# Two-block transformer, all in float32: the token mixing of the second block in a new order, with rotations by exchange of rows and values on column halves of the array

## What was changed

The work of the mixing stays in the same kernel, with the same weights stream (one piece has its columns in another order). What it does:

- **Order.** Stick-breaking scores come right after their dense block. The logs, sums and exponentials of the stick heads run during the next dense blocks; then forgetting, mla and dilated heads follow, each group's softmax with a dense block behind it on TensorE.
- **Norm and output projection.** Each group of four heads is squared, summed and normed by itself. `mixed_rows` multiplies the first 6 of 8 k-tiles by w_out between the dilated scores, and VectorE adds that to x (`rows_begun`); the last 2 k-tiles follow at the end and are added in the LayerNorm's first step.
- **Rotations.** GpSimd starts DMA transfers that copy each half of a head to the other half's partitions in a second buffer; VectorE multiplies by cos and signed sin, and adds (`turn_halves`). The key's rotated channels are turned once, not for four heads.
- **Forget gate.** It is projected with channels on partitions, beside the key's rotated channels; VectorE sums it along the tokens with a scan, and four matmuls with 4 rows add it to the scores. The query's own term is left out, since it cancels in the softmax.
- **Values.** The output of each value matmul has 64 rows, for even heads in rows 0 to 63 of the bank and for odd heads in rows 64 to 127, in turn. The three dilated branches add up in one bank. Scores take even and odd heads in turn, too.

```diff
...
                         pool.dma_start(ln_rows[:, i, :], a[name][l - DEPTH].partition_broadcast(P)).then_inc(norms_in, 16)
+                    pool.wait_ge(sem_kr_raw, l - DEPTH + 1)
+                    for lo, hi in ((64, 80), (80, 64)):
+                        pool.dma_start(prob[lo:lo + 16, 5, :], prob[hi:hi + 16, 4, :]).then_inc(sem_kr_turned, 16)
+                    pool.wait_ge(sem_mla_raw, l - DEPTH + 1)
+                    for lo, hi in ((64, 80), (80, 64)):
+                        pool.dma_start(mq_rot[lo:lo + 16], mq[hi:hi + 16]).then_inc(sem_mq_turned, 16)
+                    for i, (to, of, done) in enumerate(((dq_rot, dq, sem_dq_turned), (dk_rot, dk, sem_dk_turned))):
+                        pool.wait_ge(sem_dil_raw, 2 * (l - DEPTH) + i + 1)
+                        for lo, hi in ((0, 32), (32, 0), (64, 96), (96, 64)):
+                            pool.dma_start(to[lo:lo + 32], of[hi:hi + 32]).then_inc(done, 16)
...
                 tokens(sring, w, 0, 256)
                 channels(sring, w, [256, 384])
                 used()
+
+                def halves(v, at=0):
+                    return lambda h: v[64 * (h % 2):64 * (h % 2) + 64, at + h // 2, :]
+
+                pe.wait_ge(sem_sb_in, c(sem_sb_in))
+                for kt in range(NT):
+                    banks = [sring.fill(pe), sring.fill(pe)]
+                    for h in range(H):
+                        mm(banks[h % 2][:, h // 2 * T:(h // 2 + 1) * T], halves(sbqk, 2)(h)[:, kt * P:(kt + 1) * P],
+                           halves(sbqk)(h), inc=sring.full if h >= 2 else None)
                 w = weights()
                 channels(sring, w, [0, 128])
                 tokens(sring, w, 256, 256)
                 used()
                 w = weights()
-                tokens(vring, w, 0, 4)
-                channels(sring, w, [4, 132, 260])
-                channels(sring, w, [420 - 96], 96)
+                channels(sring, w, [0], 96)
+                channels(sring, w, [96, 224])
+                channels(sring, w, [352])
                 used()
+
+                pe.wait_ge(const_in, 32)
+                pe.wait_ge(param_in, 16 * (l + 1))
+                pe.wait_ge(sem_log_keep, c(sem_log_keep))
+                for kt in range(NT):
+                    for h0 in (0, 2):
+                        heads(vring, lambda h: [(cb("after"), slk[:, kt * 4 + h0 + h, :])]
+                              + ([(ones, slk[:, 4 + h0 + h, :])] if kt == 0 else []), 2, T)
                 pe.wait_ge(sem_lora_squares, c(sem_lora_squares))
                 bank = sring.fill(pe)
                 for i in range(2):
                     mm(bank[:, 0:T], ones, csq[:, i, :], i == 0, i == 1)
                 mm(bank[:, T:2 * T], ones, csq[:, 2, :], inc=sring.full)
 
-                def turned_halves(ring, lo=(0, 128, 256, 384)):
+                def scores(t, q_of, k_of, forget=False):
+
+                    nk = (t + 1) * P
+                    banks = [vring.fill(pe), vring.fill(pe)]
+                    for h0 in (0, 2):
+                        for h in (h0, h0 + 1):
+                            mm(banks[h % 2][:, h0 * P:h0 * P + nk], q_of(h)[:, t * P:(t + 1) * P], k_of(h)[:, 0:nk], True, not forget,
+                               vring.full if h0 and not forget else None)
+                        if forget:
+                            for h in (h0, h0 + 1):
+                                mm(banks[h % 2][:, h0 * P:h0 * P + nk], cb("forget", H)[:, h * P:(h + 1) * P], f_sum[:, 0:nk],
+                                   False, True, vring.full if h0 else None)
+
+                def turn(t, p_of):
+
+                    for kt in range(t + 1):
+                        bank = sring.fill(pe)
+                        for h in range(H):
+                            tr(bank[:, h * P:(h + 1) * P], p_of(h)[:, kt * P:(kt + 1) * P], ident, sring.full if h == H - 1 else None)
+
+                def values(bank, kts, v_of, p_of, n=P, first=True, last=True):
+
+                    for pair in range(2):
+                        for kt in range(kts):
+                            for r in range(2):
+                                h = 2 * pair + r
+                                mm(bank[64 * r:64 * r + 64, pair * n:(pair + 1) * n], v_of(kt)[:, h * 64:(h + 1) * 64], p_of(kt, h),
+                                   first and pair == 0 and kt == 0, last and pair == 1 and kt == kts - 1,
+                                   vring.full if last and h == H - 1 and kt == kts - 1 else None)
+
+                def turned_probs(pT):
+                    return lambda kt, h: pT[:, kt, h * P:(h + 1) * P]
+
+                pT0_ = pT0.unsqueeze(1)
+
+                def group_sums():
+
+                    pe.wait_ge(sem_o_squares_b, c(sem_o_squares_b))
+                    column_sums(sring, group_sq, cb("pair"), 1)
+
+                def unit_values(group, v):
+
+                    for t in range(NT):
+                        pe.wait_ge(sem_probs_ready, c(sem_probs_ready))
+                        turn(t, lambda h: prob[:, 4 * ((2 * group + t) % 3) + h, :])
+                    for t in range(NT):
+                        pe.wait_ge(sem_probs_turned, c(sem_probs_turned))
+                        values(vring.fill(pe), t + 1, lambda kt: v[:, kt, :], turned_probs(pT1 if t else pT0_))
+
+                pe.wait_ge(sem_logf_ready, c(sem_logf_ready))
+                pe.wait_ge(sem_fox_in, c(sem_fox_in))
+                for t in range(NT):
+                    scores(t, halves(foxq), halves(foxk), True)
+
+                def projected_tiles():
 
                     w = weights()
-                    channels(ring, w, lo)
+                    channels(sring, w, [0, 128, 256, 384])
                     used()
 
-                turned_halves(sring)
-
-                pe.wait_ge(const_in, 32)
-                pe.wait_ge(param_in, 16 * (l + 1))
-                pe.wait_ge(sem_logf_ready, c(sem_logf_ready))
-                bank = vring.fill(pe)
-                mm(bank[:, 0:H], cb("upto"), logf[:, 0, :])
-                mm(bank[:, H:2 * H], ones, logf[:, 0, :], True, False)
-                mm(bank[:, H:2 * H], cb("upto"), logf[:, 1, :], False, True, vring.full)
-
...
-                def values(unit):
-                    group, t = divmod(unit, NT)
-                    pe.wait_ge(sem_probs_ready, c(sem_probs_ready))
-                    attention_turn(t, lambda h: prob[:, 4 * (unit % 3) + h, :], ident)
-                    pe.wait_ge(sem_probs_turned, c(sem_probs_turned))
-                    v = foxv if group == 0 else mv
-                    heads(vring, lambda h: [(v[:, kt, (h // 2) * P:(h // 2 + 1) * P], pTb[:, kt, h * P:(h + 1) * P])
-                                            for kt in range(t + 1)])
-
-                scores(0)
...
-                           sring.full if h == h0 + 1 else None)
-                for v in (mq, mk):
-                    pe.wait_ge(sem_mla_raw, c(sem_mla_raw))
-                    for j in (0, 2):
-                        bank = vring.fill(pe)
-                        mm(bank[0:96, :], cb("rot_mla", 96)[:, 0:96],
-                           v[0:96, j:j + 2, :].rearrange("p a b -> p (a b)"), inc=vring.full)
...
-                turned_halves(sring)
-
+                    heads(sring, lambda h: [(wuq[:, k, (h0 + h) * 96:(h0 + h + 1) * 96], cqkv[:, k, :]) for k in range(2)],
+                          2, T, 96)
+                group_sums()
+                unit_values(0, foxv)
+                projected_tiles()
+                group_sums()
                 pe.wait_ge(sem_attention_inputs, c(sem_attention_inputs))
-                scores(2)
-                values(0)
-                turned_halves(sring)
-                scores(3)
-                values(1)
+                for t in range(NT):
+                    scores(t, lambda h: mq[0:96, h, :], lambda h: mk[0:96, h, :])
+                projected_tiles()
+                unit_values(1, mv)
                 w = weights()
                 tokens(sring, w, 0, 512)
                 used()
-                pe.wait_ge(sem_dil_raw, c(sem_dil_raw))
-                for v, unit in ((dq, 2), (dk, 3)):
-                    for j in (0, 2, 4):
-                        bank = vring.fill(pe)
-                        mm(bank, cb("rot64"), v[:, j:j + 2, :].rearrange("p a b -> p (a b)"), inc=vring.full)
-                    values(unit)
+                group_sums()
 
                 def dilated_scores(t, br):
-                    attention_scores(t, halves(dq, 2 * br), halves(dk, 2 * br))
-
-                def dilated_values(t):
-                    p12 = prob if t else prob_0
-                    pe.wait_ge(sem_probs_ready, c(sem_probs_ready))
-                    for br in range(3):
-                        attention_turn(t, lambda h: p12[:, 4 * br + h, :], ident)
-                        pe.wait_ge(sem_probs_turned, c(sem_probs_turned))
```

(246 more changed lines are left out.)

343 lines of the change are left out of this document (136 added, 207 removed).

## The computation

```python
def _mixing(x, w_in, b_forget, g_cq, g_ckv, w_uq, w_ukv, g_head, w_out):
    p_sb, p_fox, p_mla, p_dil = jnp.split(x @ w_in, [...], axis=-1)
    q, k, v = jnp.split(p_sb, 3, axis=-1)
    o_sb = _stick_breaking_attention(...)      # z = q k / 8; log_keep = log_sigmoid(-z) where key < query
                                               # w = exp(log_sigmoid(z) + sum of the later log_keep); w @ v
    q, k, v, f = jnp.split(p_fox, ...)
    log_f = log_sigmoid(f + b_forget)          # c = cumsum(log_f)
    o_fox = _forgetting_attention(...)         # softmax(q k / 8 + c[query] - c[key]) @ v, causal
    c_q, c_kv, k_r = jnp.split(p_mla, ...)
    q = (_rmsnorm(c_q, g_cq) @ w_uq)           # 64 plain + 32 rotated channels a head
    kv = (_rmsnorm(c_kv, g_ckv) @ w_ukv)       # 64 key + 64 value channels a head
    q_rope, k_rope = _rope(q[..., 64:]), _rope(k_r)     # one k_rope for all heads
    o_mla = _mla_attention(...)                # softmax((q_nope k_nope + q_rope k_rope) / sqrt(96)) @ v
    q, k = _rope(...), _rope(...)              # 3 branches x 4 heads x 64 channels
    o_dil = _dilated_attention(...)            # 3 softmaxes over windows, mixed by their log-sums
    o = _rmsnorm(concatenate([o_sb, o_fox, o_mla, o_dil]), g_head)   # for each head
    return o @ w_out

def _rope(x, pos):
    x1, x2 = x[..., :half], x[..., half:]
    return concatenate([x1 * cos - x2 * sin, x2 * cos + x1 * sin])
```

## Where the time went without the edit

| | before |
|---|---|
| median of 3 runs | 2003.62 us (2003.41 to 2004.84) |
| the profiled execution | 2004.43 us, span 2002.6 us |
| TensorE (PE) busy | 1805.4 us, 90% |
| VectorE, ScalarE busy | 607.9 us (30%), 374.8 us (19%) |
| chain that ended last | PE 83%, DVE 9%, ACT 6%, issue 1%, DMA 1% |
| mean granted TensorE clock | 0.941 of full |
| first layer's mixing, 940 to 1150 us | PE busy 169.4 of 210 us, by the sum of ten stretches |
| second layer's mixing, 1500 to 1690 us | PE busy 154.6 of 190 us, by the sum of nine stretches |

### Its profile

One profiled execution on the slowest core, in us unless ns is written; L12 is line 12 of the kernel. 1 busy time (PEld: TensorE's weight loads), 2 busy tenths in 40 slices (PEclk: granted clock), 3 DMA queues, 4 the chain that ended last, 5 costly groups with the idle time before them and its releaser, 6 DMA issues.

```text
span 2002.6 us, 20118 instructions
## 1 busy us (share of the span) xinstructions
PE 1805.4 (90%) x8392; PEld 1258.5 (63%) x8392; DVE 607.9 (30%) x1083; ACT 374.8 (19%) x718; POOL 29.8 (1%) x38
## 2 busy tenths in 40 slices
PE   7999898999999999999997679999898966799997
PEld 5678797856687887858766444444486754444442
DVE  1344631121344621210337341111302274421113
ACT  2221311111223111001224211000102243101001
POOL 0020000000110000000000000000000000000000
PEclk9999898999999898999997879999898978899999
DMA  6332122323242122354131029999831220289995
GB/s 272 126 126 102 67 85 85 126 97 138 87 168 101 68 85 81 130 200 152 58 126 43 0 85 419 421 428 426 369 126 64 84 84 0 85 340 424 427 426 250
DMA packets 26148, 349.65 MB, mean 175 GB/s; under 512 B 2880, under 2 KB 3008, under 8 KB 5056
## 3 DMA queue, kind: packets, MB, share of 16 engines
q1 hardware_dynamic: 24320, 338.21, 42.5%
q0 software_dynamic: 1728, 10.04, 1.2%
HBM read 347.19 MB, written 1.05 MB: 174 GB/s over the span
## 4 chain that ended last, share of the span: by engine, by line
PE 83%; DVE 9%; ACT 6%; issue 1%; DMA 1%; DVEq 0%; ACTq 0%; SPq 0%
PE to_scalar L640 50%; PE to_vector L640 32%; ACT work L1243 1%; ACT work L1266 1%; PE to_scalar L648 1%; ACT work L1253 1%; ACT work L1255 1%; DMA param<-in_param_a 1%; ACT work L1647 0%; DVE work L2098 0%; DVE work L2096 0%; DVE x L2241 0%; DVE x L2244 0%; DVE work L2093 0%; DVE work L1708 0%
## 5 line engine op out<-in xcount | busy, mean ns | idle before, releaser
L640 PE MATMUL to_scalar<-xT,weights 128*128 128x256 f32 (+2 forms) x2848 | 637.6, 386 | 4.6 <-DVEq L2026 2.8
L640 PEld LDWEIGHTS to_scalar<-xT,weights 128*128 128x128 f32 (+2 forms) x2848 | 540.1, 191 | 95.6 <-issue 5.7
L640 PE MATMUL to_vector<-weights,work 128*64 128x512 f32 (+1 forms) x1024 | 287.5, 600 | 15.6 <-DVE work L2227 12.3
L640 PE MATMUL to_vector<-work 128*128 128x128 f32 (+6 forms) x1120 | 214.5, 356 | 59.0 <-ACTq L1512 25.8
L640 PEld LDWEIGHTS to_vector<-work 128*128 128x128 f32 (+2 forms) x1120 | 160.4, 212 | 112.2 <-issue 35.9
L640 PEld LDWEIGHTS to_vector<-weights,work 128*64 128x64 f32 (+1 forms) x1024 | 105.3, 152 | 192.1 <-issue 188.0
L640 PE MATMUL to_scalar<-weights,work 128*64 128x512 f32 x768 | 171.2, 594 | 10.2 <-ACTq L1649 8.2
L1243 ACT ACTIVATE work<-to_scalar 128x512 f32<-128x512 f32 (+1 forms) x146 | 87.1, 597 | 496.0 <-PE to_scalar L640 436.1
L640 PEld LDWEIGHTS to_scalar<-weights,work 128*64 128x64 f32 x768 | 54.4, 137 | 112.9 <-issue 96.1
L640 PE MATMUL to_scalar<-weights,xT 128*128 128x256 f32 (+1 forms) x320 | 100.8, 475 | 6.0 <-ACT work L1243 6.0
L640 PE MATMUL to_vector<-work,weights 128*128 128x256 f32 x384 | 89.2, 393 | 0.0
(11 more groups left out here) (244 smaller groups left out, 1253.2 us busy)
## 6 DMA issues: line engine op xcount, KB each, us to landing
weights<-in_stream SPq DMA_DIRECT2D x156, 2048.0 KB, 10.6
weights<-in_stream SPq DMA_DIRECT2D x2, 1680.0 KB, 12.2
weights<-in_stream SPq DMA_DIRECT2D x2, 1328.0 KB, 9.5
const<-in_const_b POOLq DMA_DIRECT2D x1, 2184.0 KB, 14.8
const<-in_const_a POOLq DMA_DIRECT2D x1, 2048.0 KB, 9.5
work<-in_ln_g POOLq DMA_DIRECT2D x4, 512.0 KB, 14.3
work<-in_ln_b POOLq DMA_DIRECT2D x4, 512.0 KB, 16.1
weights<-in_stream SPq DMA_DIRECT2D x2, 1024.0 KB, 5.1
```

What stands on the lines that cost most here:

```text
L640: ins = nc.tensor.matmul(out, lhsT, rhs, start=start, stop=stop)
```

## Expected

The prediction took TensorE to bound the kernel, in the mixing too. Removed work of about 32 us and a net 7 us of waits made 39 us a layer, 78 us in all: 1925 us, between 1890 and 1957.

## On the chip

Change in run time: -6.6%.

| | before | after |
|---|---|---|
| median | 2004.23 us (2003.41 to 2008.64, 4 runs) | 1872.32 us (1868.54 to 1876.59, 4 runs) |
| ratio | 1 | 0.9338, 95% interval 0.9313 to 0.9363 |
| the profiled execution | 2004.43 us, span 2002.6 us | 1868.54 us, span 1866.7 us |
| TensorE busy | 1805.4 us, 90% | 1729.7 us, 93% |
| mean granted TensorE clock | 0.941 | 0.957 |

The account below looks back on a forecast made before the run.

Parts of the forecast that it names:

- waits would shrink by 7 us a layer, net: Mixing: stick work and output projection fill TensorE's waits, but VectorE's dilated chain and DMA exchanges remain; net gain 7 us a layer.
- The output projection was taken as 18 us: Mixing: three quarters of the output projection's 18 us were to fill the gaps of the dilated softmax.
- removed TensorE work is 32 us a layer: Mixing: narrower value matmuls, paired scores and dropped forget and rotation matmuls save TensorE about 32 us a layer.
- The new forget matmuls: Forget gate in the mixing: its new matmuls were to give back 1 us of the saved TensorE work.
- 4 us for scores on alternate row halves: Scores in the mixing: alternating row halves of the array should save about 4 us.
- two narrow matmuls run side by side on the column halves: Value matmuls, read from the expert matmuls: 64-row outputs overlap in pairs, halving an estimated 24 us to 12 us.
- The feared case: Mixing: VectorE waits for each exchange, TensorE behind it, clock falls; loses all 39 us a layer, near 2015 us; slower 0.04.

## Afterwards

### Why the prediction was right in direction and too small in size

The forecast was a faster kernel, 1925 us with a range from 1890 to 1957. The kernel took 1872.3 us, below that range. A gain of 39 us a layer had been expected, 32 from removed matmuls and 7 from waits. In the traces it was 68.5 us in the first layer: about 28 from removed matmuls, 29 from waits and 11 from the same work done in less time.

**The main cause.** TensorE bounds this kernel, and the old mixing kept it waiting: with the router behind it 53 us a layer, of which 24 are left. Its order leaves no dense work for the end, where the stick weights (5.5 us), the moves of turned probabilities (11.8) and the norm (5.9) are waited for. In the new order the stick heads' chain runs under dense blocks, and dense work stands in each softmax. Two places of that work were measured. One is a dense block of 14 us between the mla heads' scores and their values. The other is three quarters of the output projection among the dilated heads' scores and values. With the block put behind the values the kernel took 1910.1 us, 36 us more. With the projection in one piece at the end it took 1900.4 us, 26 us more. (Both differences are by the ratio to the kernel before, which took 2007.4 us beside them.) With both undone, and the pairing of neighbours too (even and odd heads in turn on the two halves of the array), the kernel took 1953.3 us, and TensorE's idle time was 49 us a layer again, nearly that of the kernel before. The pairing undone alone left it at 24, so in the new order the two places are worth 25 us of idle time, where the whole change took away 29.

These two prices hold within the new order. The waits that come back, 10.2 us for the mla probabilities and 12.7 us for the mixed ones, did not stand in the kernel before: it had 2.2 us for both. It too had a dense block between mla scores and values, and the stick heads' work in the dilated softmax. So it is shown that the new order needs these places to gain. How much of the gain the early stick heads bring is not shown, as they were not put back alone.

**Step: waits would shrink by 7 us a layer, net. This step failed.** They shrank by 29.2 and 30.9 us. The argument was that VectorE's dilated chain stays and finds less TensorE work to hide it. But in the mixing, up to the end of the projection, 40.6 us of standing still became 9.0. There were two errors in the argument.

- The output projection was taken as 18 us. That number came from a view that ended at 1155 us, in the middle of the projection; a wider one gives 30.62 us. So the work that could fill gaps was 21.4 us (5.42, 5.42 and 10.57 us in the trace after), not 13.5. Without these pieces in the softmax TensorE waits 12.7 us for the mixed probabilities, and with them not at all.
- The dense blocks were not priced as fillers. Each is 14 us long, and the mla softmax needs 11 us from the last score to the last normalised row. A block between the two hides all of that. The waits should have been read one by one, each against the work that the new order puts in front of it.

**Step: removed TensorE work is 32 us a layer.** By the rows of the first layer it is about 28 us. The values fell from 24.7 to 10.6 us, the rotations gave 9.9, the forget projection 4.6, the sums and rows of the forget gate 3.4, and the stick and dilated scores 0.9 (7.95 us before, 7.05 after). The new forget matmuls took back 4.6 us, not the 1 us of the prediction: there are eight in a layer, not four, and each costs what a whole one costs. Of the 4 us for scores on alternate row halves only that 0.9 was there. So the size of the term was near, though two of its parts were wrong.

**What no step of it had: the clock.** Busy time fell by 39.3 us in the first layer, 11 us more than the removed matmuls explain. Most of the rest is the same work at a higher clock. The dense block with the low-rank projections took 16.44 us before at a granted clock of 0.85, behind the narrow forget projection, and 13.98 us after at 1.00. Another 32 records of 256 columns took 9.82 us before at 0.72, and 7.17 us after at 1.00. The granted clock of the stretch rose from 0.88 to 0.92. It was lower again in the kernels with waits put back: 0.90 at 37 us of idle time, with the projection at the end or the block moved, and 0.86 at 49 us with three things undone. The Trainium skill, "TensorE: Matmul & The Clock Gate", section "HAM oscillation — how this bites in real kernels", says that a burst of matmuls behind a long enough wait starts at the low clock again, each time. The traces bear this out in part: with the block put behind the values, the four transposes that follow a wait of 8.1 us took 1.11 us, where four in the kernel before took 0.60 us. But idle time alone does not order the clocks, as the kernel before had 0.88 at 53 us, and the clock also fell where TensorE did not wait at all (below).

**Step: two narrow matmuls run side by side on the column halves.** Right in kind, but the row that it was read from does not show it: 1024 records of 600 ns in 287.5 us of busy time overlap, and so do the full-width ones (2848 of 386 ns in 637.6 us). What shows it is that 32 narrow records of 512 columns take half the time of 32 full ones:

```profile
1128.06 7.09 PE L665 MATMUL to_scalar<-weights,work 128*64 128x512 f32 x32 [1.00 <-issue]
...
1020.43 14.00 PE L665 MATMUL to_scalar<-weights,xT 128*128 128x512 f32 x32
```

With only the neighbours on both kinds of halves put out of turn the kernel took 1893.8 us, 20 us more by the ratio, 14 of it in the mixings. In the first layer 5 us of that are the forgetting heads' scores and only about 2 us the values. So most of the 14 us that the values gained came with the narrow form itself. What this is worth depends on the order around it, and that was missing. The halves alone in the old kernel gave 6 us, as the old stage turned part of the saved time into waits and ran part of its tail at the lower clock, where 16 narrow records took 1.98 us and not 1.09.

**The feared case: waits for each exchange by DMA.** It did not happen. (Its 2015 us do not follow from its terms either: with all 39 us a layer lost the time would be 2004 us.) VectorE does wait for the transfers, 17.3 us in two waits, but no wait of TensorE stands behind them, as a dense block runs over each of the two:

```profile
DVE work L2170 <- DMA work<-work: 17.3, 2, 9.1
...
work<-work POOLq DMA_DIRECT2D x16, 192.0 KB, 6.2
...
work<-work POOLq DMA_DIRECT2D x2, 64.0 KB, 2.1
work<-work POOLq DMA_DIRECT2D x2, 16.0 KB, 3.8
```

With the dilated heads' exchange put back as six matmuls (twelve records) a layer the kernel took 1891.0 us, so this part of the change gives 18 us, by the ratio; 16 of them lie in the mixings. The Trainium skill, "DMA: Bandwidth & Descriptors", section "Anatomy of one DMA — SWDGE (gpsimd) path", puts a transfer at 2.0 us plus its bytes at 436 GB/s, which makes an estimate of about 2.5 us for 192 KB. Here such a transfer took 6.2 us (median), four at a time beside the stream of weights, and the measurement decides. A 64 KB one took 2.1 us, as that rule has it, and a 16 KB one 3.8 us.

**What stays open.** The two moves (62 us), the neighbours (20 us) and the dilated rotations (18 us) make about 100 of 132 us, if the last adds to the others as the first three do. By the lengths of the mixings in the traced executions the four make 92 of 136 us. The rest, about a third, belongs to the stick heads' earlier place, the forget gate on channels, the mla rotations, the narrower form of the value matmuls and the norms by group. Those were not run one by one.

### What to carry to other kernels

Where one engine bounds the kernel and still waits in a stage, list its waits and the independent dense work that could stand in each; a wait goes away when what is moved into it is longer than the chain it waits for, as here 14 us of dense work over an 11 us softmax. A projection over several groups can be cut by k-tiles, so that all groups but the last fill the last group's softmax. Price shorter matmuls only after that: in a stage full of waits they took 10.4 and 7.5 us of busy time off the two layers, and 6 us in all off the kernel's time.

### What the hardware showed that was not expected

- Value matmuls with 64 output rows and 128 columns gain twice. Sixteen records took 2.05 us with 128 rows, 1.58 us with 64 rows out of turn, and 1.09 us in turn on the two column halves. For 64 input rows, turns between the row halves changed nothing at 256 columns (1.13 and 1.14 us for eight records).
- Matmuls with 4 input rows are no cheaper than whole ones. Four records of 256 columns took 1.12 us, where four of 64 rows on both row halves in turn took 0.70 us; eight whole ones took 1.89 us.
- The granted clock can fall with no wait at all. In the forgetting heads' scores TensorE was busy for 6.96 of 6.96 us, with matmuls of 64 and of 4 rows, and the clock was 0.77. Out of turn it was busy for 11.97 of 11.97 us, and the clock was 0.66. The last of those matmuls ran at the lower level (1.2 GHz), and in the changed kernel the dense block behind them took 15.88 us, not 14. In its second layer the same scores took 5.49 us at 1.00, and the clock fell in the dense block behind them (15.77 us, 0.89).
